# A diffusion backbone on 8 cores: when the first modulation columns are added, where the state tables are transposed, and in which order VectorE builds them

## The chip, the cores and the metric

The kernel runs as one launch on all 8 cores of one Trainium2 chip. Every core has its own engines: TensorE (PE, with its weight loads PEld), VectorE (DVE), ScalarE (ACT), GpSimd (POOL) and SyncE (SP), which issues most of the DMAs. The eight programs are the same; each core computes its own 128 latent and 16 context tokens, and for the state-space scan a part of everything that these need. The metric is the time of one execution on the device in microseconds (us), that of the slowest of the 8 cores.

## The reference

One trunk layer, once for 128 context tokens with the conditioning vector `c_ctx` and once for 1024 latent tokens with `c`. Cut to what matters here:

```python
def _adaln(cvec, w, b):
    m = jnp.dot(jax.nn.silu(cvec), w) + b            # 1024 -> 6 * 1024
    return [t[:, None, :] for t in jnp.split(m, 6, axis=-1)]

def _ssm_mixer(u, p, h0):                            # 32 groups of 16 channels, 64 complex states each
    ...
    for d in range(2):                               # forward and backward
        a_bar, b_bar = _discretize(...)              # a_bar = exp(a * dt), b_bar = (a_bar - 1) / a * b
        bu = jnp.einsum("gnp,blgp->blgn", b_bar, uc)
        ...
        _, h = lax.associative_scan(_combine, (..., bu), reverse=rev, axis=1)
        y = y + jnp.real(jnp.einsum("gpn,blgn->blgp", cmat, h))
    ...

def _layer(x, cvec, p, rows, h0):
    sh1, sc1, g1, sh2, sc2, g2 = _adaln(cvec, p["w_ada"], p["b_ada"])
    h = _rmsnorm(x, p["norm_mix"]) * (1 + sc1) + sh1
    proj = jnp.dot(h, p["w_in"])
    pool_out = _pool_mixer(proj[..., :D_POOL], p["pool_w"], p["pool_scale"], rows)
    ssm_out, finals = _ssm_mixer(proj[..., D_POOL:], p, h0)
    mix = jnp.dot(jnp.concatenate([pool_out, ssm_out], axis=-1), p["w_out"])
    x = x + g1 * mix.astype(x.dtype)
    h = _rmsnorm(x, p["norm_mlp"]) * (1 + sc2) + sh2
    f = jnp.square(jax.nn.relu(jnp.dot(h, p["w_mlp1"])))
    return x + g2 * jnp.dot(f, p["w_mlp2"]).astype(x.dtype), finals
```

## The kernel before, in words

All engines are programmed by hand: each runs its own list of instructions in order, and semaphores tie them together. An instruction that waits holds everything behind it on its engine. Every large weight goes through TensorE as a high and a low part (`w_hi`, `w_lo`), and so does the activation (`z_hi`, `z_lo`), so each product is three matmuls.

**Modulation.** The 1024 x 6144 matrix comes in 24 units of 1 MB through a ring of four buffers (`raw`, line 529); two units make one half `h`. For a half, PE runs 64 small matmuls (L1362), ACT copies the row out (`ada_row`, L732), PE transposes it to columns (`ada_turn`, L1369), and DVE adds the bias (`mods_out(h)`, L993). Up to half 5 the columns share one place in PSUM, so PE begins half `h` only when `mods_out(h - 1)` is done. Halves 0 and 1 give the scale `SCL[0]` (L1127), with which POOL multiplies every tile of x (`scaled(t)`, L622). Halves 2 and 3 give the shift, from which PE makes shift rows (`shift_padded` L1149, 32 matmuls at L1452, `cond_row` L1152, L1457) and ACT the two tensors `shift_all` (L789) that are added to each projection.

**Projection.** Nine tiles of 128 tokens (eight latent, one context). For each: x lands (`load_x`, SP, L540), POOL scales it, ACT makes `z_hi` (L745) and DVE `z_lo` (L1105), PE runs 24 matmuls of 512 columns (L1383 to L1385), DVE scales and shifts the result (`project_out`, L1097 and L1114). The row scale comes from ACT's `root(t)` (L737, L739) on a second copy of the tile (`x_by_token`, `load_x_rows`, SP, L534, two buffers: rows of tile t wait for `root(t - 2)`). In ACT's list `root(t + 1)` opens step t of the tile loop, `turned` follows, then `tile_hi(t + 2)`.

**Tables.** Powers of the state matrix (L1022 to L1059), then 18 small operations `squared_power` for its 16th, 32nd and 64th power (L1062 to L1067, 128 x 32 each, all operands in SBUF), which POOL reads late, near 127 us. Then tables in 8 quarters: `to_re` and `to_im` (into `to_state_t`) and `from_re`, `from_im` (into `from_state`, the same memory). DVE makes one with three operations (L1083 to L1085), with one operand in PSUM; POOL makes its own with three (L613 to L615), all in SBUF. `to_state_t` goes through PE transposes in 16 banks of four (`turn_tables`, L1425) and ACT copies (`turned`, L770), two banks in turn: the third transposed bank waits for the first copy. A `from` quarter q may be written only when bank 2q + 1 is transposed. The constant `TABLES` says which quarters DVE makes in which tile; `ADA_AT` says that PE runs halves 4 and 5 after tiles 2 and 4, and each one's transpose a tile later.

After the ninth tile come sums for the row scales (`near_sums`, L1379), the pooling mixer, states and scans, the output projection and the MLP, which take the rest of the span.

Of the kernel before, what the change touches and what calls it, by code (L numbers as in the profile page):

```python
# [20 lines left out]
ALU = mybir.AluOpType  # L21
ACT = mybir.ActivationFunctionType

P = 128
CORES = 8
D = 1024
KB = D // P
# [22 lines left out]
SH1, SC1, G1, SH2, SC2, G2 = range(6)  # L50
# [8 lines left out]
G_ORDER = list(range(G_DVE, G)) + list(range(G_DVE // 2, G_DVE)) + list(range(G_DVE // 2))  # L59
ADA_AT = {2: 4, 4: 5}  # L60

TABLES = (((0, 3), (0, 4)), ((0, 5), (0, 6)), ((0, 7), (1, 6), (1, 7)), ((2, 0), (2, 1)), ((2, 2), (2, 3)), ((2, 4), (2, 5)),
          ((2, 6), (2, 7)), (), ())
ADA_STATES = {8: 6}
CTX_AT = 2
N_SHARED = G - G_DVE + G_DVE // 2
# [15 lines left out]
V_C, V_MIX, V_MLP, V_OUT, V_PS, V_BADA, V_END = 0, 16, 24, 32, 40, 44, 92  # L82


def build(nc, vec, par, b_in, c_in, dskip, masks, sel, inv_count, ctx_mats, pool_w, x_tiles, x_rows, x_own, w_in_ssm, stream, y_out, state_out):
# [15 lines left out]
    def small(name, shape, dt=F32):  # L101
        n = 4
        for x in shape[1:]:
            n *= x
        n = (n + 31) // 32 * 32
        base[0] += n
        assert base[0] <= 224 * KBYTE, base[0] - 224 * KBYTE
        return at(name, shape, base[0] - n, dt)
# [70 lines left out]
    VEC = small("vectors_sb", [P, V_END])  # L179
    CV = small("cond", [P, KB, 32])  # L180
    MOD = small("mods", [P, 6, KB, 2])
    SCL = [small(f"scale{i}", [P, KB, 2]) for i in range(2)]
# [56 lines left out]
    s = type("Sems", (), sem)  # L239
# [470 lines left out]
    def _(act):  # L710
# [17 lines left out]
        def ada_out(h):  # L728
            act.wait_ge(s.ada_used, 2 * (h + 1))
            if h >= 2:  # L730
                act.wait_ge(s.ada_t, h - 1)
            S.activation(ROW[h % 2][:], ada_rows(h), ACT.Copy).then_inc(s.ada_row, 1)  # L732

        def root(t):

            act.wait_ge(xt_in[t % 2], 16 * (t // 2 + 1))
            S.activation(XT[t % 2][:], XT[t % 2][:], ACT.Square, accum_out=SSC[:, t:t + 1]).then_inc(s.sq, 1)  # L737
            act.wait_ge(s.sq, t + 1)
            S.activation(RSC[:, t:t + 1], SSC[:, t:t + 1], ACT.Sqrt, bias=EPSB[:], scale=1.0 / D).then_inc(s.root, 1)  # L739

        def tile_hi(t):
            act.wait_ge(s.z, t + 1)
            if t >= 2:
                act.wait_ge(s.pj_mm, t - 1)
            S.activation(ZH[t % 2][:], XR[t % 3][:], ACT.Copy).then_inc(s.z_hi, 1)  # L745
            if t < L:
                S.activation(ZP[:, :, :, t, :], XR[t % 3][:, :, 0:3 * NR].rearrange("p k (m r) -> p k m r", m=3), ACT.Copy).then_inc(s.near, 1)
            else:
                S.activation(ZC[:], XR[t % 3][:, :, 0:CTX_NEAR], ACT.Copy).then_inc(s.near, 1)
# [18 lines left out]
        def turned(i):  # L768
            act.wait_ge(s.wt_mm, i + 1)
            S.activation(WT[:, 2 * i:2 * i + 2].rearrange("p g c n -> p (g c n)"), PS[:, 6 + i % 2, :], ACT.Copy).then_inc(s.wt_ready, 1)  # L770
# [21 lines left out]
        for t in range(TILES):  # L792
            if t + 1 < TILES:
                root(t + 1)
            if 2 <= t < 6:
                for i in range(4 * t - 8, 4 * t - 4):
                    turned(i)
            if 1 <= t < TILES - 2:
                tile_hi(t + 2)
            if t in ADA_AT:  # L800
                ada_out(ADA_AT[t])
            if t == TILES - 1:
                act.wait_ge(s.st_mm, 1)
                S.activation(RSC[:, CTX_STAT:CTX_STAT + 1], PS[:, 3, 3 * P:3 * P + 1], ACT.Sqrt, bias=EPSB[:], scale=1.0 / D).then_inc(s.near_root, 1)
                act.wait_ge(s.wt_mm, 16)
                S.activation(RSB[:].rearrange("p m j r -> p (m j r)"), PS[:, 3, 0:3 * P], ACT.Sqrt, bias=EPSB[:], scale=1.0 / D).then_inc(s.near_root, 1)
# [108 lines left out]
        for n in range(PAIR_OUT, PAIR_UP):  # L915
            i = n - PAIR_OUT
# [48 lines left out]
    def _(dve):  # L965
# [11 lines left out]
        def then(ins):  # L977
            settled(post(ins))

        tt, ts, stt = V.tensor_tensor, V.tensor_scalar, V.scalar_tensor_tensor  # L980
# [8 lines left out]
        def mods_out(h):  # L989
            part, nh = ADA_PARTS[h // 2], h % 2  # L990
            dve.wait_ge(s.ada_t, h + 1)
            o = V_BADA + part * KB + 4 * nh
            tt(MOD[:, part, 4 * nh:4 * nh + 4, :], ada_columns(h).rearrange("p (t m) -> p t m", t=4)[:, :, 0:2],  # L993
               VEC[:, o:o + 4].unsqueeze(2).to_broadcast([P, 4, 2]), ALU.add).then_inc(s.mods, 1)
# [39 lines left out]
        then(tt(ZI[:], M3[:], RD[:], ALU.mult))  # L1034

        for n in (1, 2, 4):
            shape = [P, G, n]
            br, bi = (t[:, :, n:n + 1].to_broadcast(shape) for t in PW)
            lo, hi = slice(1, n + 1), slice(n + 1, 2 * n + 1)
            t0, t1 = (t[:, 0:G * n].rearrange("p (g n) -> p g n", n=n) for t in PT)  # L1040
            then(tt(pr[:, :, hi], pr[:, :, lo], br, ALU.mult))
            then(tt(t0, pi[:, :, lo], bi, ALU.mult))
            then(tt(pi[:, :, hi], pr[:, :, lo], bi, ALU.mult))
            then(tt(t1, pi[:, :, lo], br, ALU.mult))
            then(tt(pr[:, :, hi], pr[:, :, hi], t0, ALU.subtract))
            then(tt(pi[:, :, hi], pi[:, :, hi], t1, ALU.add))

        for c in range(2):
# [3 lines left out]
            V.tensor_copy(PFR[N:P, c], PW[c][N:P, :, L:0:-1]).then_inc(s.dve, 1)  # L1052
            count[0] += 4
        dve.wait_ge(s.dve, count[0])
        then(V.tensor_copy(AI[0][:, 1], pi[:, :, L]))
        V.tensor_copy(AR[0][:], pr[:, :, L]).then_inc(s.pow_ready, 1)
        dve.wait_ge(s.pow_ready, 1)
# [2 lines left out]
        def squared_power(i, signal=False):  # L1060
            a, b = AR[i][:], AI[i][:, 1]
            then(tt(AR[i + 1][:], a, a, ALU.mult))  # L1062
            then(tt(AI[i + 1][:, 0], b, b, ALU.mult))
            then(tt(AR[i + 1][:], AR[i + 1][:], AI[i + 1][:, 0], ALU.subtract))
            then(tt(AI[i + 1][:, 1], a, b, ALU.mult))
            then(ts(AI[i + 1][:, 1], AI[i + 1][:, 1], 2.0, None, ALU.mult))
            ins = ts(AI[i + 1][:, 0], AI[i + 1][:, 1], -1.0, None, ALU.mult)  # L1067
            if signal:
                ins.then_inc(s.a_pow, 1)
            else:  # L1070
                then(ins)

        for i in range(3):
            squared_power(i, i == 2)
        n_tab = [0]

        def table(out, c, first, second, p_re, p_im, op, ready, q):
# [25 lines left out]
        def tile_lo(t):  # L1103
            dve.wait_ge(s.z_hi, t + 1)
            tt(ZL[t % 2][:], XR[t % 3][:], ZH[t % 2][:].bitcast(F32), ALU.subtract).then_inc(s.z_lo, 1)  # L1105
# [14 lines left out]
            tt(lo[:, c], raw_of(w)[:, c], hi[:, c].bitcast(F32), ALU.subtract).then_inc(s.w_lo_v, 1)  # L1120


        dve.wait_ge(s.vec_in, 16)
        mods_out(0)
        mods_out(1)
        dve.wait_ge(s.mods, 2)
        stt(SCL[0][:], MOD[:, SC1], 1.0, VEC[:, V_MIX:V_MIX + KB].unsqueeze(2).to_broadcast([P, KB, 2]), ALU.add, ALU.mult).then_inc(s.scl, 1)  # L1127
        split_lo(W_SSM)
        tile_lo(0)
        split_lo(W_SSM + 1)  # L1130
# [19 lines left out]
        dve.wait_ge(s.sel_in, 16)  # L1150
        for cond in range(2):
            V.tensor_copy(CSEL[cond][:], SEL[:, cond:cond + 1].to_broadcast([P, P])).then_inc(s.csel, 1)  # L1152

        def from_re(q):
            dve.wait_ge(s.wt_mm, 2 * q + 2)
# [6 lines left out]
        for t in range(TILES):  # L1162
            if t:
                project_out(t)
            if 0 < t < TILES - 2:
                tile_lo(t + 2)
            for table_of, q in TABLES[t]:
                (to_re if table_of == 0 else to_im if table_of == 1 else from_re)(q)
            if t == 0:
                project_out(t)  # L1170
            if t - 1 in ADA_AT:
                mods_out(ADA_AT[t - 1])

        dve.wait_ge(s.near_root, 2)
        V.reciprocal(RSC[:, CTX_STAT:CTX_STAT + 1], RSC[:, CTX_STAT:CTX_STAT + 1]).then_inc(s.rinv, 1)
# [104 lines left out]
        for n in range(PAIR_OUT, PAIR_UP):  # L1280
            i = n - PAIR_OUT
# [29 lines left out]
        for n in range(PAIR_UP, PAIR_DOWN):  # L1311
            i = n - PAIR_UP
# [11 lines left out]
        for n in range(PAIR_DOWN, PAIRS):  # L1324
            i = n - PAIR_DOWN
# [22 lines left out]
    def _(pe):  # L1348
# [38 lines left out]
        def project(t, turns=()):  # L1387

            turns = list(turns)
            pe.wait_ge(s.z_lo, t + 1)  # L1390
            if t >= 3:
                pe.wait_ge(s.p2, t - 2)
            for k in range(KB):
                if t == 0 and k % 4 == 0:
                    pe.wait_ge(s.w_lo_v, k // 4 + 1)
                    pe.wait_ge(s.w_lo_g, k // 4 + 1)
                last = three(PS[:, 3 + t % 3, :], (ZH[t % 2][:, k, :], ZL[t % 2][:, k, :]), (WIH[:, k, :], WIL[:, k, :]), k == 0, k == KB - 1)
                if k % 2 == 0 and turns:
                    turn_tables(turns.pop(0))
                if t == TILES - 1 and k in (4, 6):  # L1400
                    turn_chunks(k // 2 - 2)
            last.then_inc(s.pj_mm, 1)
# [54 lines left out]
            mm(PS[:, 7 - cond, :], CSEL[cond][:], SHR[:], start=True, stop=True).then_inc(s.shb_mm, 1)  # L1457
        for t in range(TILES):
            if t >= 2:
                project(t, range(4 * t - 8, 4 * t - 4) if t < 6 else ())  # L1460
            if t in ADA_AT:
                pe.wait_ge(s.shb, 2)
                ada_half(ADA_AT[t])
            if t - 1 in ADA_AT:
                ada_turn(ADA_AT[t - 1])
# [201 lines left out]
        for n in range(PAIR_DOWN, PAIRS):  # L1667
            free_pair(n)
            for u in range(4):
                i, h = u // 2, u % 2  # L1670
# [149 lines left out]
```

## Time and profile before

| | us |
|---|---|
| median of 2 runs (406.12 and 411.39) | 408.75 |
| the profiled execution | 408.29 |
| its span on the slowest core (core 5) | 406.5 |
| spans of the cores 0 to 7 | 400.9, 402.8, 405.4, 405.5, 403.1, 406.5, 396.8, 403.4 |
| PE, DVE, ACT, POOL busy (share of the span) | 329.4 (81%), 298.4 (73%), 188.5 (46%), 150.9 (37%) |

Times in the profile are us from the start of a core's span. A row of the timeline gives start, duration, engine, source line, operation, destination, sources and shape; in square brackets stands how long the engine had been idle and what released it. PEclk is the granted clock of TensorE as a share of its full 2.4 GHz (1.00 is 2.4, 0.50 is 1.2 GHz); DMA is the busy share of the core's 16 DMA engines.

### The profile page before, as it was taken

The page shows a single profiled execution, that of the slowest core. Times are in us where ns is not written, and L with a number is a line of the kernel's source. Part 1 is how long each engine was busy: PE and PEld are TensorE (multiplying, and loading weights), DVE is VectorE, ACT ScalarE, POOL GpSimd, SP SyncE. Part 2 cuts the span into 40 slices and gives each one's busy share as a digit, 9 for nine tenths or more (in the row PEclk, how much of TensorE's full clock was granted, in tenths as well). Part 3 has the DMA queues.
Part 4 walks back from the last instruction along what each step waited for, and adds up shares of the span by engine and source line. Part 5 has one row for each costly group of instructions (what it writes and reads, how often), then busy time and mean ns, then how long its engine had stood idle before and what let it go on. Part 6 is the DMA issues. An engine that isn't in the chain of part 4 may idle for free.

```text
span 406.5 us, 8017 instructions; the slowest of 8 cores (396.8 to 406.5 us)
## 1 busy us (share of the span) xinstructions
PE 329.4 (81%) x3220; PEld 292.3 (72%) x3220; DVE 298.4 (73%) x568; ACT 188.5 (46%) x325; POOL 150.9 (37%) x191
## 2 busy tenths in 40 slices
PE   1344959598999999996466888689999998999992
PEld 1133833486787697985354788589999998999992
DVE  4848894679776496996996669908998985666724
ACT  4013143456350804695215857325756664545411
POOL 0009397679988522999998000000000000000000
PEclk9999968699899989999557999889999999999996
DMA  7999845898510305707988745897889887677101
GB/s 182 322 335 339 288 114 198 259 316 306 201 60 2 52 2 196 247 3 94 267 172 360 258 159 162 249 330 275 240 287 254 270 254 270 223 294 238 75 0 58
DMA packets 22740, 83.44 MB, mean 205 GB/s; under 512 B 6960, under 2 KB 11184, under 8 KB 14384
## 3 DMA queue, kind: packets, MB, share of 16 engines
q1 hardware_dynamic: 21952, 82.79, 64.0%
q8 instruction: 25, 0.41, 0.4%
q10 hardware_dynamic: 752, 0.15, 0.2%
q14 instruction: 11, 0.09, 0.1%
HBM read 79.95 MB, written 0.62 MB: 198 GB/s over the span
## 4 chain that ended last, share of the span: by engine, by line
PE 48%; DVE 21%; POOL 15%; ACT 6%; issue 5%; DMA 4%; DVEq 0%; ACTq 0%; POOLq 0%
PE psum L1608 23%; PE psum L1609 8%; PE psum L1362 3%; POOL states L409 2%; POOL states L412 2%; DVE w_lo L1120 2%; POOL fold_g L403 2%; PE psum L1383 2%; PE psum L1385 2%; POOL fold_g L404 2%; PE psum L1384 2%; DVE z_lo L1105 2%; DMA raw<-stream 2%; PE psum L1452 2%; DMA x_by_token<-x_rows 1%
## 5 line engine op out<-in xcount | busy, mean ns | idle before, releaser
L1120 DVE TENSOR_TENSOR w_lo<-raw,w_hi 128x2048 fp32r<-128x2048 f32 x36 | 82.5, 2291 | 27.2 <-ACT w_hi L766 27.2
L766 ACT ACTIVATE w_hi<-raw 128x2048 fp32r<-128x2048 f32 x36 | 68.7, 1912 | 24.2 <-PE psum L1609 20.5
L1608 PE MATMUL psum<-h_mlp,w_hi 128*128 128x288 f32 x256 | 64.9, 348 | 0.0
L1608 PE MATMUL psum<-hidden,w_hi 128*128 128x288 f32 x256 | 63.5, 342 | 1.4 <-DVE hidden L1309 1.4
L1609 PE MATMUL psum<-h_mlp,w_lo 128*128 128x144 f32 x256 | 59.5, 232 | 0.0
L1609 PE MATMUL psum<-hidden,w_lo 128*128 128x144 f32 x256 | 58.8, 230 | 0.0
L1362 PE MATMUL psum<-raw,cond 128*32 128x128 f32 x768 | 33.9, 347 | 27.5 <-DMA raw<-stream 14.0
L1362 PEld LDWEIGHTS psum<-raw,cond 128*32 128x32 f32 x768 | 28.3, 140 | 31.0 <-issue 24.5
L1609 PEld LDWEIGHTS psum<-h_mlp,w_lo 128*128 128x128 f32 x256 | 50.1, 196 | 0.0
L1608 PEld LDWEIGHTS psum<-h_mlp,w_hi 128*128 128x128 f32 x256 | 49.3, 193 | 0.2 <-issue 0.2
L1608 PEld LDWEIGHTS psum<-hidden,w_hi 128*128 128x128 f32 x256 | 48.3, 188 | 1.6 <-DVE hidden L1309 1.6
L1609 PEld LDWEIGHTS psum<-hidden,w_lo 128*128 128x128 f32 x256 | 49.1, 192 | 0.0
L1383 PE MATMUL psum<-w_in_hi,z_hi 128*128 128x512 f32 x72 | 32.3, 449 | 6.5 <-DVE z_lo L1105 6.5
L622 POOL TENSOR_TENSOR x<-x,scale 128x1024 f32<-128x1024 f32 x9 | 19.3, 2140 | 41.0 <-DVE scale L1127 28.5
L900 ACT ACTIVATE lo_sum<-psum 128x288 f32<-128x288 f32 x26 | 10.7, 411 | 48.6 <-PE psum L1609 48.6
L1384 PE MATMUL psum<-w_in_lo,z_hi 128*128 128x512 f32 x72 | 29.6, 411 | 0.0
L1385 PE MATMUL psum<-w_in_hi,z_lo 128*128 128x512 f32 x72 | 29.6, 411 | 0.0
L1258 DVE TENSOR_TENSOR gemm_sum<-lo_sum,psum 128x288 f32<-128x288 f32 x26 | 11.8, 452 | 20.1 <-ACT lo_sum L900 19.2
L732 ACT ACTIVATE ada_row<-psum 128x128 f32<-128x128 f32 x12 | 3.3, 277 | 49.7 <-PE psum L1362 49.6
L1105 DVE TENSOR_TENSOR z_lo<-x,z_hi 128x1024 fp32r<-128x1024 f32 x9 | 18.0, 2002 | 5.3 <-ACT z_hi L745 5.3
L1383 PEld LDWEIGHTS psum<-w_in_hi,z_hi 128*128 128x128 f32 x72 | 14.6, 203 | 10.1 <-DVE z_lo L1105 6.8
L833 ACT ACTIVATE states<-psum 64x256 f32<-64x256 f32 x64 | 14.8, 280 | 13.1 <-PE psum L1544 11.7
(299 smaller groups left out, 717.6 us busy)
## 6 DMA issues: line engine op xcount, KB each, us to landing
raw<-stream SPq DMA_DIRECT2D x63, 1024.0 KB, 6.7
x<-x_tiles SPq DMA_DIRECT2D x9, 512.0 KB, 12.9
x_by_token<-x_rows SPq DMA_DIRECT2D x9, 512.0 KB, 11.1
raw_in<-w_in_ssm SPq DMA_DIRECT2D x2, 1024.0 KB, 20.8
local<-kernels SPq DMA_DIRECT2D x8, 128.0 KB, 5.3
local<-kernels SPq DMA_DIRECT2D x16, 64.0 KB, 5.5
x_own_sb<-x_own SPq DMA_DIRECT2D x1, 576.0 KB, 6.5
y_out<-h_mlp_full SPq DMA_DIRECT2D x2, 288.0 KB, 2.2
```

Source lines behind the costliest of these rows:

```text
L622: GP.tensor_tensor(x, x, SCL[0][:, :, cond_of(t):cond_of(t) + 1].to_broadcast([P, KB, P]), ALU.mult).then_inc(s.z, 1)
L766: S.activation(split_bufs(w)[0], raw_of(w)[:], ACT.Copy).then_inc(s.w_hi, 1)
L833: S.activation(dst[f], columns[f].rearrange("p c (r e) -> p c e r", e=L), ACT.Copy).then_inc(s.s_ev, 1)
L1105: tt(ZL[t % 2][:], XR[t % 3][:], ZH[t % 2][:].bitcast(F32), ALU.subtract).then_inc(s.z_lo, 1)
L1120: tt(lo[:, c], raw_of(w)[:, c], hi[:, c].bitcast(F32), ALU.subtract).then_inc(s.w_lo_v, 1)
L1258: tt(SUM[n % 2][:], LOT[n % 2][:], pair_banks(n)[:, :, 0:OWN], ALU.add).then_inc(s.g_sum, 1)
L1362: last = mm(ada_rows(h)[32 * t:32 * t + 32, :], CV[:, 4 * kh + k, :], RAW[n % RING][:, k * 512 + t * P:k * 512 + (t + 1) * P], start=(kh = ...
L1383: mm(out, sh, mh, start=first, stop=False)
L1384: mm(out, sh, ml, start=False, stop=False)
L1385: return mm(out, sl, mh, start=False, stop=last)
L1608: mm(o[:, 0:HL], hi[:, c], rows[:, k, :], start=(first and k == k0), stop=(last and k == k1 - 1), skip_group_check=True)
L1609: ins = mm(o[:, 0:OWN], lo[:, c], rows[:, k, 0:OWN], start=False, stop=(last and k == k1 - 1), skip_group_check=True)
```

## The change

- DVE adds the columns of half 0 before the last step of the powers, and those of half 1, with the scale `SCL[0]`, right after the powers are copied out. Before, both came after the 18 squared powers.
- The 18 squared powers move behind the two `cond_row` copies, ahead of the tile loop.
- PE transposes and ACT copies the 16 banks of `to_state_t` in tiles 3 to 6, four in each, where it was tiles 2 to 5.
- DVE's tables are spread with at most two in a tile: tile 1 makes one where it made two, tile 2 two where it made three, and the `from` tables come one tile later.
- In the tile loop of DVE the columns of halves 4 and 5 come ahead of the tables of their tile, and no longer behind them.

```diff
-TABLES = (((0, 3), (0, 4)), ((0, 5), (0, 6)), ((0, 7), (1, 6), (1, 7)), ((2, 0), (2, 1)), ((2, 2), (2, 3)), ((2, 4), (2, 5)),
-          ((2, 6), (2, 7)), (), ())
+TABLES = (((0, 3), (0, 4)), ((0, 5),), ((0, 6), (0, 7)), ((1, 6), (1, 7)), ((2, 0), (2, 1)), ((2, 2), (2, 3)),
+          ((2, 4), (2, 5)), ((2, 6), (2, 7)), ())
...
-            if 2 <= t < 6:
-                for i in range(4 * t - 8, 4 * t - 4):
+            if 3 <= t < 7:
+                for i in range(4 * t - 12, 4 * t - 8):
                     turned(i)
...
         for n in (1, 2, 4):
+            if n == 4:
+                dve.wait_ge(s.vec_in, 16)
+                mods_out(0)
...
         dve.wait_ge(s.dve, count[0])
+        mods_out(1)
+        dve.wait_ge(s.mods, 2)
+        stt(SCL[0][:], MOD[:, SC1], 1.0, VEC[:, V_MIX:V_MIX + KB].unsqueeze(2).to_broadcast([P, KB, 2]), ALU.add, ALU.mult).then_inc(s.scl, 1)
         then(V.tensor_copy(AI[0][:, 1], pi[:, :, L]))
...
-        for i in range(3):
-            squared_power(i, i == 2)
...
-        dve.wait_ge(s.vec_in, 16)
-        mods_out(0)
-        mods_out(1)
-        dve.wait_ge(s.mods, 2)
-        stt(SCL[0][:], MOD[:, SC1], 1.0, VEC[:, V_MIX:V_MIX + KB].unsqueeze(2).to_broadcast([P, KB, 2]), ALU.add, ALU.mult).then_inc(s.scl, 1)
         split_lo(W_SSM)
...
             V.tensor_copy(CSEL[cond][:], SEL[:, cond:cond + 1].to_broadcast([P, P])).then_inc(s.csel, 1)
+        for i in range(3):
+            squared_power(i, i == 2)
...
             if 0 < t < TILES - 2:
                 tile_lo(t + 2)
+            if t - 1 in ADA_AT:
+                mods_out(ADA_AT[t - 1])
             for table_of, q in TABLES[t]:
                 (to_re if table_of == 0 else to_im if table_of == 1 else from_re)(q)
             if t == 0:
                 project_out(t)
-            if t - 1 in ADA_AT:
-                mods_out(ADA_AT[t - 1])
...
-                project(t, range(4 * t - 8, 4 * t - 4) if t < 6 else ())
+                project(t, range(4 * t - 12, 4 * t - 8) if 3 <= t < 7 else ())
```

## Rows read from the trace of the kernel before

**Rows 1.** Span and mean granted TensorE clock of each core.

```profile
core 2: 405.4 us, clock 0.926
...
core 5: 406.5 us, clock 0.924
```

**Rows 2.** PE's waits, core 5, by stretch: total us, times, longest.

```profile
PE psum L1362 <- DVE mods L993: 10.7, 2, 9.2
...
PE psum L1425 <- ACT to_state L770: 4.5, 1, 4.5
...
PE psum L1362 <- DVE mods L993: 2.8, 1, 2.8
```

**Rows 3.** Core 5, 20 to 29 us: first and last square, half 1.

```profile
20.79 0.19 DVE L1062 TENSOR_TENSOR a_re<-a_re 128x32 f32<-128x32 f32 x1
...
24.57 0.18 DVE L1067 TENSOR_SCALAR a_im<-a_im 128x32 f32<-128x32 f32 x1
...
24.97 3.64 PE L1362 MATMUL psum<-raw,cond 128*32 128x128 f32 x64 [9.23 <-DVE mods L993]
```

**Rows 4.** One DMA issue, 3.0 to 3.8 us: the fourth unit, us to landing.

```profile
raw<-stream SPq DMA_DIRECT2D x1, 1024.0 KB, 16.8
```

**Rows 5.** Core 5: length, busy PE, PEld, DVE, ACT, POOL, PEclk, DMA share, GB/s.

```profile
36.00:49.50 13.50, 13.48 (x48) 10.70 (x48) 10.41 (x9) 1.47 (x2) 7.11 (x4) 1.00 0.94 331
77.50:82.70 5.20, 5.13 (x17) 4.10 (x17) 1.92 (x4) 1.60 (x3) 0.99 (x1) 0.56 0.96 280
82.70:84.70 2.00, 2.00 (x66) 1.77 (x65) 1.15 (x2) 1.47 (x2) 0.64 (x1) 1.00 1.08 352
84.70:92.00 7.30, 7.30 (x40) 6.05 (x41) 7.09 (x8) 3.86 (x8) 6.99 (x6) 1.00 1.00 316
...
102.40:106.00 3.60, 3.52 (x64) 3.22 (x64) 3.53 (x5) 0.00 (x0) 3.44 (x3) 0.53 0.01 2
...
113.50:131.00 17.50, 17.50 (x90) 14.23 (x88) 13.16 (x21) 5.55 (x11) 14.91 (x23) 1.00 0.01 4
```

**Rows 6.** ACT's timeline, core 2: z_hi of tile 2 and row of half 3.

```profile
51.44 1.05 ACT L745 ACTIVATE z_hi<-x 128x1024 fp32r<-128x1024 f32 x1
...
55.45 0.26 ACT L732 ACTIVATE ada_row<-psum 128x128 f32<-128x128 f32 x1
```

**Rows 7.** The two cond_row copies on core 2: min, median, max ns.

```profile
L1152 DVE COPY cond_row<-sel_sb x2: 1092/1514/1937, 56.5 to 58.3; 128x128 f32<-128x128 f32 x2
```

**Rows 8.** The same two copies on core 1.

```profile
L1152 DVE COPY cond_row<-sel_sb x2: 215/215/215, 56.3 to 56.4; 128x128 f32<-128x128 f32 x2
```

**Rows 9.** Timeline of core 2, DVE and POOL, 46 to 69 us.

```profile
46.34 2.04 POOL L622 TENSOR_TENSOR x<-x,scale 128x1024 f32<-128x1024 f32 x1 [6.30 <-DMA x<-x_tiles]
...
56.44 1.90 POOL L622 TENSOR_TENSOR x<-x,scale 128x1024 f32<-128x1024 f32 x1
...
58.30 1.05 POOL L613 TENSOR_TENSOR table_tmp_g<-b_bar,pow_to 128x512 f32<-128x512 f32 x1
...
59.36 0.68 DVE L1083 TENSOR_TENSOR psum<-b_bar,psum 128x512 f32<-128x512 f32 x1
...
67.38 1.23 DVE L1105 TENSOR_TENSOR z_lo<-x,z_hi 128x1024 fp32r<-128x1024 f32 x1 [1.37 <-ACT z_hi L745]
```

**Rows 10.** Timeline of core 5, DVE and POOL, 145 to 150 us.

```profile
145.93 2.42 POOL L689 TENSOR_TENSOR d_diag<-d_skip,identity 16x512 f32<-16x512 f32 x2 [7.99 <-issue]
146.35 1.09 DVE L1191 TENSOR_TENSOR win_cols<-win_cols 128x192 f32<-128x192 f32 x1
...
149.28 0.29 DVE L1198 TENSOR_TENSOR win_rows<-win_cols 128x128 f32<-128x128 f32 x1
```

**Rows 11.** The first sums after the ninth tile, core 2.

```profile
L1379 PE MATMUL psum<-sums_diagonal,ones x2: 486/538/590, 127.2 to 127.6; 128*128 128x384 f32 x2
```

**Rows 12.** SP's timeline, core 5: issue of the rows of tile 3.

```profile
70.12 0.33 SPq L534 DMA_DIRECT2D x_by_token<-x_rows  x1
```

**Rows 13.** ACT's timeline, core 5: the square sum of tile 4.

```profile
85.73 1.06 ACT L737 ACTIVATE x_by_token<-x_by_token 128x1024 f32<-128x1024 f32 x1 [0.70 <-DMA x_by_token<-x_rows]
```

## The prediction

> **What bounds the kernel now.** I read four views in this order: the spans of the cores, PE's waits by stretch, the timelines of single engines up to 131 us, and busy time by stretch.
>
> The spans say which cores matter. Cores 2 and 5 are the slow ones, 405.4 and 406.5 us [rows 1]. The profiled execution took 408.29 us, so 1.8 us lie around the span of core 5. That execution is 0.5 us below the median of 408.75, inside the two runs shown (406.12 and 411.39), and I work against it.
>
> All that changes lies ahead of the near sums, which begin at 127.2 us on core 2 [rows 11] and at about 131 on core 5, where the stretch of the last tiles ends [rows 5]. No later instruction moves relative to them, and in the last tiles the DMA stands still (share 0.01 [rows 5]), so no transfer can be in the way there. From the near sums to the end it is then 405.4 - 127.2 = 278.2 us on core 2 and 406.5 - 131.0 = 275.5 on core 5. Core 2 has the longer tail, so it sets the limit once core 5 catches up. The question is only when the near sums begin.
>
> PE's waits on core 5 show what the change aims at: 9.2 us before half 1, 4.5 us for the first copy of a transposed bank, and 2.8 us before half 5 [rows 2].
>
> **Early columns.** PE's wait of 9.23 us ended at 24.97 [rows 3], so the transposed half 0 was ready near 15.7. DVE came to it only behind the 18 squares (20.79 to 24.75 us [rows 3], 0.22 each). After the change half 1 is limited by its second unit, which lands at about 3.3 + 16.8 = 20.1 [rows 4]. Half of 3.64 us [rows 3] remains then, so it ends at 21.9 and no longer at 28.6, 6.7 us earlier. DVE waits some 3 us in the two new places. Behind it stand copies of powers and the weight split, whose weights land later, so I cost this at nothing; without that cover it would be those 3 us.
>
> The gain does not travel whole. The third tile of x is what the next steps need, and the DMA runs at 0.94 of its time from 36 to 49.5 us [rows 5]. A load issued earlier into a full queue lands no earlier. On core 2 POOL gets this tile at 46.34 and takes 2.04 us [rows 9]. ACT's row of half 3 comes 4.0 us after the start of that tile's z_hi (51.44 to 55.45 [rows 6]): 46.3 + 2.0 + 4.0 = 52.4. Another 1.2 us for PE's transpose and DVE's columns make 53.6 for the shift columns. Before, the cond_row copies behind them began at 56.5 [rows 7]. So core 2 gains 2.8 us, with bounds of 0 (POOL's tile lands later by as much) and 6.7.
>
> **Banks one tile later.** 16 banks in four tiles before and after: the same work. PE's 4.5 us wait came because the first copy stood in ACT's list behind the square sum of tile 3, whose rows had not landed. One tile later it stands behind that of tile 4, rows that on core 5 were used at 85.73 [rows 13], 15.6 us after those of tile 3 were issued at 70.12 [rows 12]. If that issue moves forward by the early gain, the rows are there when PE comes to the banks. Gain: the PE wait, up to 4.5 us; loss at most the same wait one tile later. I take it as gone, since tile 3 itself comes late (below). POOL's from_im tables wait a tile longer for their banks and hold back its scaling of tiles 6 to 8; POOL is busy 14.9 of 17.5 us in the last tiles [rows 5], and tile 6 is needed only at 113.5, so 0 to 2 us, taken as 0. SP's loads of tile 6 and the units behind it wait for z_lo of tile 3, also moved, and they have time, since the DMA is idle from 102 us on [rows 5].
>
> **Columns of halves 4 and 5 ahead of tables.** The wait of 2.8 us goes, and half 5 then runs warm: 2.0 us as half 4 at clock 1.00, not 3.6 at 0.53 [rows 5]. Gain 2.8 + 1.6 = 4.4 us. Tables come 0.5 us later, in tiles that have room.
>
> **The squares.** They are the costly part. They leave a place where POOL was idle and enter one, from about 55 us, where POOL makes tables without pause. The two cond_row copies show what that means: 215 ns each on core 1 with POOL quiet [rows 8], 1092 and 1937 ns on core 2 [rows 7], where they lie under POOL's 1.90 us and 1.05 us operations at 56.44 and 58.30 [rows 9]. Additions with both inputs in SBUF show it too: 1.09 us beside POOL's 2.42 us, and 0.29 once it is free [rows 10].
>
> The Trainium skill ("SBUF — State Buffer", section "SBUF: two separate sides") says the same as a rule: VectorE, with two SBUF inputs or in a two-port mode, and GpSimd share a port pair under an exclusive lock for the whole instruction. The trace agrees (1937 against 215 ns); by the rule alone each square would wait out one POOL operation, the second rival below.
>
> Place and price on core 2: the shift columns at 53.6, two cond_row copies that each wait out a POOL operation bring the squares to 55.9. POOL's operations there follow each other every 1.3 us on the mean, the scaling included (eight from 55.1 to 65.5; two stand in [rows 9]). Lower bound: unhindered, 18 x 0.22 = 4.0 us, ending at 59.9. Two squares per POOL operation: 9 x 1.3 = 11.7, ending at 67.6. One per POOL operation: 18 x 1.3 = 23.4, ending at 79.3. Many of the squares depend on the one before, so POOL can often slip in, but not each time. I take the middle of the two hindered cases, rounded down, 72.
>
> **The sum.** After the squares DVE must do two tables, two projections and z_lo of tile 3 before PE can begin tile 3. On core 2 this took from 59.36 to 68.61, 9.25 us, of which 1.37 was a wait for z_hi [rows 9] that now is over: 7.9. So tile 3 begins at 72 + 7.9 = 79.9.
>
> From there to the near sums, by core 5: before, tile 3 began at 84.7 and the sums came at 131.0, 46.3 us [rows 5]. Take off 4.4 for half 5. Add the cold start of tile 3, since PE will have stood idle for some ten microseconds: as after the idle time before, clock 0.56 for 5.2 us [rows 5], a loss of 0.44 x 5.2 = 2.3. Add four banks more in these tiles: a tile with four takes 7.3, one without 17.5 / 3 = 5.8 [rows 5], so 1.5 to 1.8. That makes 46.3 - 4.4 + 2.3 + 1.8 = 46.0. Near sums on core 2: 79.9 + 46.0 = 125.9, which is 1.3 us earlier than before. Span 125.9 + 278.2 = 404.1; with 1.8 around it **406 us**. Core 5 has a tail shorter by 2.7 us and the same steps, so it ends ahead of core 2 unless its squares end that much later.
>
> **Rivals.**
>
> *The squares cost little* (POOL pauses, or gives way). Tile 3 then could begin at 59.9 + 7.9 = 67.8, and the gate is the first copy of a bank behind tile 4's square sum. On core 5, with the rows of tile 3 issued 4.8 us earlier (the middle of 2.8 and 6.7): 70.1 - 4.8 + 15.6 = 80.9 [rows 12, 13]. After that some 43.6 us remain (46.0 less the two banks that PE can turn before it needs the copy and their place in the tile): near sums at 124.5, and 275.5 + 1.8 behind them make 402. For it: a square is short, 0.19 us [rows 3], and may slip into the gap between two POOL operations. Against it: the waits of [rows 7].
>
> *Each square waits out a POOL operation.* Squares end at 79.3 or, without the scaling among them (18 x 1.13), at 76.2; tile 3 begins at 84 to 87, near sums at 130 to 133, and the time is 410 to 413. It decides from a last square at 73.2 on: 127.2 - 46.0 - 7.9. This is the one that ends above the time before. For it: both copies of [rows 7] waited. Against it: two squares that do not depend on each other can follow in one turn.
>
> *The change does not do what it says.* The third tile of x lands later by what was gained, and the wait for the first bank copy reappears in tile 4 at its old 4.5 us: 406 + 2.8, about 408 to 409.
>
> **How the numbers follow.** Forecast 0.5, with its own range 403 to 408.5; squares cheap 0.24; each square waiting 0.18; nothing gained 0.08. The predicted time is that of the first, 406. To leave out no more than 0.2 the range takes in both neighbours: 400.5 to 413. Faster or slower by 2% (about what a measurement of this kernel tells from no change) means below 400.1 or above 416.5. Only the low end of the cheap case reaches the first, 0.08, and only the long end of the second rival the other, 0.05; the rest is 0.87.
>
> **What would show it.** In the profile after: half 1 ending near 22 us; POOL's scaling of the third tile still at 45 to 47; shift columns on core 2 near 53.6; squares from 56 to about 72, many of 1 us and more; tile 3 on PE near 80 with a wait for z_lo; no wait before half 5 and clock 1.00 in it; near sums on core 2 near 126. Squares of 0.2 us throughout, or ending after 73, would make the prediction wrong to one side or the other; so would a third tile that lands 3 us earlier, or a wait for bank copies of several microseconds in tile 3.

## The result, and the profile after

The change makes the kernel faster by 1.1%: ratio of the changed kernel to the one before 0.989, 95% interval 0.987 to 0.991, medians 404.58 us (30 runs) and 408.58 us (29 runs). The profiled execution took 402.99 us, 5.3 us less than that of before. I forecast 406 with a range of 400.5 to 413, and no change that a 2% bound would tell; both hold. The profiled execution lies 3.0 us under the forecast.

In some executions, of the kernel before too, several cores show a mean granted clock near 0.88 instead of 0.94 and take up to 13 us longer behind the near sums; the ratios leave out the executions that this lengthened most, the medians do not, and so the experiments are read by the start of the near sums as well as by the ratio.

Spans of the cores, after:

```profile
core 2: 401.2 us, clock 0.931
...
core 5: 398.7 us, clock 0.940
```

Core 5 gained 7.8 us, core 2 4.2 us [rows 1]. The near sums on core 2 [rows 11] begin at 124.8, forecast 125.9:

```profile
L1380 PE MATMUL psum<-sums_diagonal,ones x2: 486/538/590, 124.8 to 125.2; 128*128 128x384 f32 x2
```

Over the eight cores they begin at 121.3 to 124.8 us, mean 122.8; before, at 118.6 to 131.1, mean 125.8. The mean moved by 3 us, the last core by 6. The cores now stand close together, and what holds them is the same on each: on all eight the near sums begin 45.6 to 46.6 us after the end of z_lo of tile 3, where it was 49.6 to 58.6 us before.

DVE on core 2, timeline, from the scale to z_lo of tile 3 (start, duration, engine, line, operation):

```profile
23.51 0.17 DVE L1060 SCALAR_TENSOR_TENSOR scale<-mods,vectors_sb 128x16 f32<-128x16 f32 x1
...
54.49 0.18 DVE L1148 COPY shift_padded<-mods 128x16 f32<-128x16 f32 x1
54.58 1.24 DVE L1151 COPY cond_row<-sel_sb 128x128 f32<-128x128 f32 x2
55.73 1.26 DVE L1068 TENSOR_TENSOR a_re<-a_re 128x32 f32<-128x32 f32 x1
57.03 0.19 DVE L1069 TENSOR_TENSOR a_im<-a_im 128x32 f32<-128x32 f32 x1
57.25 1.78 DVE L1070 TENSOR_TENSOR a_re<-a_re,a_im 128x32 f32<-128x32 f32 x1
...
71.84 0.18 DVE L1073 TENSOR_SCALAR a_im<-a_im 128x32 f32<-128x32 f32 x1
...
77.99 1.22 DVE L1109 TENSOR_TENSOR z_lo<-x,z_hi 128x1024 fp32r<-128x1024 f32 x1
```

The 18 squares now stand between 55.73 and 72.02 us, 16.3 us where they took 4.0 [rows 3]. Twelve of them take 0.93 us or more and six take 0.18 to 0.19. Twelve POOL operations end in that stretch, and each of the twelve long squares ends 0.03 to 0.06 us after one of them. On the other cores 10 or 11 squares are long, and as many POOL operations end: one square waits out each POOL operation, and the rest go through in 0.2 us behind one that has waited. POOL's side on core 2, timeline:

```profile
47.07 1.90 POOL L622 TENSOR_TENSOR x<-x,scale 128x1024 f32<-128x1024 f32 x1 [9.37 <-DMA x<-x_tiles]
...
57.02 1.96 POOL L622 TENSOR_TENSOR x<-x,scale 128x1024 f32<-128x1024 f32 x1
58.94 1.05 POOL L613 TENSOR_TENSOR table_tmp_g<-b_bar,pow_to 128x512 f32<-128x512 f32 x1
```

The 1.78 us square of 57.25 ends as POOL's 1.96 us scaling ends. The third tile of x is scaled at 47.07, no earlier than before [rows 9].

PE's waits on core 5 up to 130 us (total, times, longest):

```profile
PE psum L1384 <- DVE z_lo L1109: 16.1, 2, 8.3
...
PE psum L1363 <- DVE mods L993: 0.4, 1, 0.4
```

Of the waits of [rows 2] only 0.4 us for columns is left, and none for a bank copy. In their place PE waits 7.8 us of these 16.1 before tile 3, for z_lo behind the squares. Two stretches of core 2 (length, busy PE, PEld, DVE, ACT, POOL, PEclk, DMA share, GB/s), the start of tile 3 and half 5:

```profile
79.20:82.00 2.80, 2.73 (x9) 2.24 (x10) 2.66 (x6) 1.64 (x4) 1.77 (x1) 0.50 0.16 22
...
95.70:97.70 2.00, 2.00 (x66) 1.69 (x64) 1.33 (x3) 1.71 (x3) 1.92 (x2) 1.00 1.03 420
```

Tile 3 starts at clock 0.50, and half 5 takes 2.0 us at full clock, 3.6 before [rows 5].

### The profile page after: what moved, and what is told of

Its sections match the earlier page's. It is cut to its first block, busy times and chain, and to the rows that moved or that the text cites. A ratio compares the mean times of both kernels' runs of the same rounds, so it can differ in the third digit from the quotient of the medians.

```text
span 401.2 us, 8020 instructions; the slowest of 8 cores (397.3 to 401.2 us)
## 1 busy us (share of the span) xinstructions
PE 325.0 (81%) x3220; PEld 289.4 (72%) x3220; DVE 305.3 (76%) x568; ACT 188.8 (47%) x325; POOL 148.6 (37%) x191
## 4 chain that ended last, share of the span: by engine, by line
PE 51%; POOL 16%; DVE 14%; DMA 7%; issue 6%; ACT 4%; SPq 1%; DVEq 0%; POOLq 0%; ACTq 0%
PE psum L1609 23%; PE psum L1610 9%; DMA raw_in<-w_in_ssm 6%; PE psum L1384 3%; PE psum L1386 3%; PE psum L1385 3%; PE psum L1487 3%; POOL states L409 3%; POOL states L412 2%; DVE w_lo L1124 2%; POOL fold_g L403 2%; POOL fold_g L404 2%; PE psum L1426 2%; DMA raw<-stream 2%; PE psum L1594 1%
## 5 line engine op out<-in xcount | busy, mean ns | idle before, releaser
L1363 PEld LDWEIGHTS psum<-raw,cond 128*32 128x32 f32 x768 | 27.3, 138 | 21.0 <-issue 10.3
L1545 PE MATMUL psum<-u_chunks,to_state 128*128 128x155 f32 x128 | 19.7, 302 | 2.8 <-DVE states L1226 2.2
```

Of the source, the lines that this page charges most:

```text
L1363: last = mm(ada_rows(h)[32 * t:32 * t + 32, :], CV[:, 4 * kh + k, :], RAW[n % RING][:, k * 512 + t * P:k * 512 + (t + 1) * P], start=(kh = ...
L1545: last = mm(PS[:, state_bank(n), c * (ULAT + UROW):(c + 1) * (ULAT + UROW)], WT[:, g, c, :], UF[:, g, UPAD:], start=(c == 0), stop=True, s ...
```

## The experiments

All ratios are to the kernel before, measured in the same session. The near sums are those of the one profiled execution of each kernel, over the eight cores; the changed kernel was profiled twice (changed, after_again), and its means differ by 0.6 us.

| kernel | ratio (95%) | near sums: mean, last core |
|---|---|---|
| before | 1 | 125.8, 131.1 |
| changed | 0.989 (0.987 to 0.991) | 122.8, 124.8 |
| a_cols01 | 1.010 (1.004 to 1.017) | 126.4, 128.7 |
| a_banks | no interval (one run of 409.0 us; before 410.6) | 126.2, 128.9 |
| a_cols45 | 0.996 (0.990 to 1.003) | 122.7, 126.4 |
| a_squares | no interval (two runs, 411.8 and 414.0 us; before 410.6) | 127.4, 129.2 |
| u_cols01 | 0.991 (0.988 to 0.994) | 123.0, 124.8 |
| u_banks | 0.986 (0.982 to 0.990) | 120.2, 122.2 |
| u_cols45 | 0.989 (0.984 to 0.995) | 121.4, 121.6 |
| u_both | 1.002 (0.999 to 1.005) | 126.5, 127.2 |
| after_again | 0.996 (0.993 to 1.000) | 122.2, 123.7 |
| m_sq_wait | 0.990 (0.985 to 0.995) | 121.2, 124.8 |
| m_sq_wait_turn | 0.979 (0.974 to 0.984) | 116.2, 119.3 |
| m_turn_pool | 0.986 (0.984 to 0.989) | 115.6, 117.4 |

The theory under test: the early columns gain some microseconds up to the shift, the squares under POOL take them back, and the columns of halves 4 and 5 bring the rest. The rivals: the squares do not matter, or another part brings the gain.

**One part alone: the early columns (a_cols01).**

```diff
+            if n == 4:
+                dve.wait_ge(s.vec_in, 16)
+                mods_out(0)
...
         dve.wait_ge(s.dve, count[0])
+        mods_out(1)
+        dve.wait_ge(s.mods, 2)
+        stt(SCL[0][:], ...).then_inc(s.scl, 1)
         then(V.tensor_copy(AI[0][:, 1], pi[:, :, L]))
...
         for i in range(3):
             squared_power(i, i == 2)
-        dve.wait_ge(s.vec_in, 16)
-        mods_out(0)
-        mods_out(1)
-        dve.wait_ge(s.mods, 2)
-        stt(SCL[0][:], ...).then_inc(s.scl, 1)
```

> The kernel before with one part of the change: the columns of halves 0 and 1 and the scale are added early; the 18 squares follow right behind them, where POOL is idle, and not under POOL's tables. Theory (the early columns bring 2.8 us on core 2 and more on core 5, and the squares under POOL take most of it back): half 1 ends near 22 us, squares stay at 0.2 us, near sums on core 2 at 124 to 125, 405 to 406 us, ratio 0.990 to 0.994. Rival (the early columns bring nothing, because the third tile of x lands when it did): 408 to 409, ratio 0.998 to 1.002.

Neither: it is slower, 1.010, and the near sums come no earlier. DVE on core 2, and below it POOL:

```profile
26.58 1.78 DVE L1070 TENSOR_TENSOR a_re<-a_re,a_im 128x32 f32<-128x32 f32 x1
...
31.72 1.82 DVE L1073 TENSOR_SCALAR a_im<-a_im 128x32 f32<-128x32 f32 x1
33.46 1.48 DVE L1126 TENSOR_TENSOR w_in_lo<-raw_in,w_in_hi 128x1280 fp32r<-128x1280 f32 x1
```

```profile
26.51 1.81 POOL L628 TENSOR_TENSOR w_in_lo<-raw_in,w_in_hi 128x768 fp32r<-128x768 f32 x1 [2.74 <-ACT w_in_hi L766]
```

A square that starts just behind POOL's weight split waits it out. The squares take 9.0 us (24.58 to 33.54) and hold back DVE's weight split, and so the start of PE's first tile, 36.1 to 37.3 us on the eight cores where it was 35.1 to 36.0 before and is 30.6 to 33.0 with the whole change. On core 2:

```profile
36.13 0.80 PE L1384 MATMUL psum<-w_in_hi,z_hi 128*128 128x512 f32 x1 [14.82 <-DVE z_lo L1111]
```

Half 2 follows on PE 12 to 14 us behind that start, so the shift columns come at 56.2 to 59.5 us, on the mean 1.2 us later than before. The early scale itself set POOL going (first scaling at 21.87 us on core 2, 29.24 before), and so took away the place in which the squares were free. The near sums, 0.6 us later on the mean, are 0.15 of the 1.0%; the rest lies behind them and is not put down to the edit.

**One part alone: the squares (a_squares).** The loop of three `squared_power` moves behind the `cond_row` copies in the kernel before, nothing else.

> The kernel before with only the 18 squares moved behind the two cond_row copies; the columns of halves 0 and 1 stay in their place in the text and come up by the 4 us that the squares leave. Theory (each group of two squares waits out one POOL operation): squares end near 71 to 73 us on core 2, tile 3 starts near 80, the 2.8 us wait before half 5 stays, near sums on core 2 at 127 to 129, 408 to 410 us, ratio 0.998 to 1.005. Rival (the squares are hidden behind the wait for shift_all and tile 3 starts near 75): 405 to 407, ratio 0.991 to 0.997.

The squares end at 67.4 to 70.2 us and z_lo of tile 3 at 74.6 to 77.4, 3 to 5 us earlier than expected. The near sums on core 2, 128.2, come where the theory had them, but by another path: the wait before half 5 does not stay at 2.8 us but grows, to 5.4 us on core 5 and 6.1 on core 2. The scale is ready at 25 us here too and the third tile of x is scaled near 45: the columns come early just because the squares have left.

**Undone alone: the early columns (u_cols01).** The columns of halves 0 and 1 and the scale go back ahead of the weight splits; everything else as in the change.

> The changed kernel with the columns of halves 0 and 1 and the scale put back ahead of the weight splits, as in the text before; the squares stay behind the cond_row copies, so the columns come up by the 4 us that the squares left. Theory (what matters is that the squares are gone from there, and the third tile of x lands near 45 us in any case): scale near 25 us and not 23, POOL's scaling of the third tile and the shift columns where the change has them (44 to 47, 52 to 54), ratio to the kernel before within 0.003 of the changed kernel's in the same runs. Rival (the early columns are worth their 2 us): near sums 2 us later than with the change, ratio 0.004 to 0.006 above it.

In the trace the theory holds: scale at 24.7 to 25.8 us, shift columns at 52.7 to 54.7, near sums 123.0 against 122.2 and 122.8 in the two profiles of the changed kernel. The ratio does not bear it out: 0.991 is 0.005 below that of the changed kernel in the same session (after_again), more than the 0.003 allowed, but away from the rival. Writing these columns earlier brings nothing that can be seen; taking the squares out of their way does.

**One part alone: banks and tables (a_banks), columns of halves 4 and 5 (a_cols45).** Each is the part of the diff, alone.

> The kernel before with the banks turned in tiles 3 to 6 and the tables spread as in the change, nothing else. Theory (PE's wait of 4.5 us for the first bank copy goes and tile 3 starts no earlier than its z_lo allows): the wait on to_state falls under 1 us, near sums 1 to 3 us earlier, 406 to 407.5 us, ratio 0.993 to 0.998. Rival (the wait only moves to tile 3, behind the square sum of tile 4): a wait on to_state of 3 to 5 us in tile 3, 408 to 409, ratio 0.998 to 1.003.

> The kernel before with the columns of halves 4 and 5 ahead of the tables of their tile, nothing else. Theory (the wait of 2.8 us before half 5 goes and half 5 runs at full clock, 1.6 us less): near sums 4 to 4.5 us earlier, 404 to 405 us, ratio 0.988 to 0.991. Rival (the last tiles wait for DVE's tables anyway, so the time comes back as a wait in tiles 5 to 8): 407.5 to 409, ratio 0.997 to 1.001.

PE's waits on core 5, 60 to 130 us, a_banks and then a_cols45:

```profile
PE psum L1425 <- ACT to_state L770: 6.3, 1, 6.3
```

```profile
PE psum L1425 <- ACT to_state L770: 3.4, 1, 3.4
```

In a_banks the rival holds: the wait for the first bank copy moves to tile 3, behind the square sum of tile 4, and is longer there (4.5 in [rows 2]) and longer than the rival's 3 to 5 us. But the wait before half 5 is gone on core 5 in it as well (0.7 us at most on any core), although the columns still stand behind the tables. In a_cols45 the near sums come 3.1 us earlier on the mean, less than the 4.0 to 4.5 expected; its ratio cannot be told from no change. On the mean of the near sums this part alone brings as much as the whole change (122.7 and 122.8); only its last core is later (126.4 against 124.8).

**Undone alone, and both (u_cols45, u_banks, u_both).** From the changed kernel, the columns of halves 4 and 5 go back behind the tables; or the banks go back to tiles 2 to 5 with the old `TABLES`; or both.

> The changed kernel with the columns of halves 4 and 5 put back behind the tables of their tile. Theory (they bring 4.4 us of the near sums, in full): a wait of 2 to 3 us before half 5, half 5 at the lower clock, near sums at 126 to 129 us, ratio to the kernel before 0.998 to 1.003. Rival (they bring half or less, since DVE's tables are spread evenly now): near sums at 123 to 126, ratio 0.988 to 0.994.

> The changed kernel with the banks back in tiles 2 to 5 and the tables spread as before. Theory (PE's wait for the first bank copy would lie in tile 2, under the wait for the squares, and cost nothing, and one tile of banks less follows the squares): near sums 0 to 2 us earlier than with the change, ratio to the kernel before 0.983 to 0.990. Rival (the move of the banks is worth PE's old wait): near sums 2 to 4 us later than with the change, ratio 0.993 to 0.999.

> The changed kernel with both the banks and tables and the columns of halves 4 and 5 put back; early columns and the place of the squares stay. Theory (the spread tables and the early columns each take away the same wait before half 5, so that undoing one alone costs nothing): the wait before half 5 is back with 2 to 5 us, half 5 at the lower clock, near sums 3 to 5 us later than with the banks alone put back (119 to 122 there), ratio to the kernel before 0.993 to 1.000. Rival (neither takes it away): no such wait, ratio 0.984 to 0.989.

PE's waits on core 2, 60 to 130 us, u_cols45, u_banks and u_both in turn:

```profile
PE psum L1384 <- DVE z_lo L1109: 8.0, 1, 8.0
```

```profile
PE psum L1384 <- DVE z_lo L1109: 5.6, 1, 5.6
PE psum L1426 <- ACT to_state L770: 2.5, 1, 2.5
```

```profile
PE psum L1426 <- ACT to_state L770: 4.8, 1, 4.8
PE psum L1363 <- DVE mods L993: 3.6, 1, 3.6
```

My theory of u_cols45 falls: without the reordered columns there is no wait before half 5, and the ratio is that of the change; the near sums, 121.4, are earlier than either guess. DVE's timeline on core 5 of u_cols45, the last table of the tile and then the columns:

```profile
91.55 0.69 DVE L1089 TENSOR_TENSOR to_state_t<-to_state_t,psum 128x512 f32<-128x512 f32 x1
92.27 0.17 DVE L993 TENSOR_TENSOR mods<-psum,vectors_sb 128x8 f32<-128x8 f32 x1
```

Tile 4 ends on PE at that time, so the columns are just ready. Only with both undone is the wait back, 3.6 us, the near sums are 4.3 us later than in after_again (126.5 against 122.2) and 6.3 later than in u_banks (3 to 5 expected), and the ratio is 1.002. On core 2 of u_both DVE is busy without a gap from z_lo of tile 3 to these columns (76.6 to 97.6 us), with seven tables and a copy of powers in between; in u_cols45 five tables stand there, and the columns come at 91.7. The banks are not in DVE's list, so of the two things that go back together it is the tables that delay the columns. The spread tables and the reordered columns each remove the same wait, and the forecast credited it to one part alone.

What the parts are worth is read from the end of z_lo of tile 3 to the near sums, on the mean of the cores: 49.9 us in u_both, 44.5 in u_banks, 45.9 in the changed kernel. The wait and the slower half 5 behind it cost 5.4 us; the later banks, with the spread tables, cost 1.4.

u_banks also bears on the banks, though their move and the spread tables were not tried apart. Their old wait would lie beside the wait for z_lo (5.6 + 2.5 us, against one wait of 8.5 in after_again), so moving them gains nothing, and the near sums are 2.0 to 2.5 us earlier without the move. The 1.4 us of this that lie behind z_lo of tile 3 are near the 1.5 to 1.8 us at which the forecast priced four more banks there. The ratios, 0.986 and 0.989, do not tell the two kernels apart.

**The changed kernel once more (after_again).**

> The changed kernel itself, for comparison on the same chip. Squares end at 68 to 72 us, tile 3 starts at 75 to 79, no wait before half 5, near sums at 121 to 125, ratio to the kernel before 0.986 to 0.991.

Near sums, squares (68.2 to 70.9 us) and waits are where they were. The ratio, 0.996, is less of a gain than the 0.986 to 0.991 expected and than the 0.989 of the 30 runs, and their intervals do not meet. Only one of these executions was profiled (403.75 us), so where the others lost time is not shown; a difference of 0.007 between ratios of different sessions tells nothing here.

**The squares where POOL is idle (m_sq_wait).**

```diff
-        mods_out(1)
-        dve.wait_ge(s.mods, 2)
-        stt(SCL[0][:], ...).then_inc(s.scl, 1)
         then(V.tensor_copy(AI[0][:, 1], pi[:, :, L]))
...
+        for i in range(3):
+            squared_power(i, i == 2)
+        mods_out(1)
+        dve.wait_ge(s.mods, 2)
+        stt(SCL[0][:], ...).then_inc(s.scl, 1)
         n_tab = [0]
...
             V.tensor_copy(CSEL[cond][:], ...).then_inc(s.csel, 1)
-        for i in range(3):
-            squared_power(i, i == 2)
```

> The changed kernel with the 18 squares put into DVE's wait for half 1, ahead of the columns of half 1, where POOL has nothing to do yet. Theory (the squares under POOL set the start of tile 3, and once they are gone the copy of the first bank, behind the square sum of tile 4, sets the pace): squares of 0.2 us, scale near 25 us, z_lo of tile 3 near 69 and not 79, but PE waits 5 to 9 us for to_state in tile 3; near sums 0 to 2 us earlier than with the change, ratio to the kernel before 0.983 to 0.990. Rival (the squares were the only limit): near sums on most cores 4 us or more earlier than with the change, ratio 0.978 or less. Second rival (the squares were never in the way): near sums where the change has them, tile 3 near 79.

As the theory had it, in size too. All squares take 0.18 or 0.19 us (21.32 to 25.3 on core 2), z_lo of tile 3 is done at 68.8 and not 79.2, and the near sums come at 121.2 on the mean, against 122.2 and 122.8 in the two profiles of the changed kernel, with the last core no earlier than there; the ratio, 0.990, is that of the change. The 10 us turned into another wait. PE's waits on core 2, and ACT's timeline:

```profile
PE psum L1426 <- ACT to_state L770: 8.7, 1, 8.7
```

```profile
80.84 1.06 ACT L737 ACTIVATE x_by_token<-x_by_token 128x1024 f32<-128x1024 f32 x1 [8.56 <-DMA x_by_token<-x_rows]
...
82.23 1.06 ACT L770 ACTIVATE to_state<-psum 128x512 f32<-128x512 f32 x2
```

ACT stands still for 8.56 us for the rows of tile 4, and the bank copies that PE needs are in its list behind them.

**Copies ahead of the square sum (m_sq_wait_turn).**

```diff
-            if t + 1 < TILES:
-                root(t + 1)
             if 3 <= t < 7:
                 for i in range(4 * t - 12, 4 * t - 8):
                     turned(i)
+            if t + 1 < TILES:
+                root(t + 1)
```

> The kernel m_sq_wait with the four bank copies of a tile ahead of the square sum of the next tile in ACT's list. Theory (then only the landing of x limits): no wait for to_state above 1 us, tile 5 starts 4 to 5 us after its x lands near 78, near sums at 117 to 121 us, ratio to the kernel before 0.972 to 0.980. Rival (DVE's tables or POOL become the limit in tiles 5 to 8): near sums at 122 to 124, ratio 0.983 to 0.988.

This beats both kernels: 0.979, median 398.61 us, near sums at 116.2 on the mean. The waits for to_state shrink to 3.3 us in two on core 2, the longer 2.1, where none above 1 us was expected. POOL on core 2:

```profile
76.58 1.91 POOL L622 TENSOR_TENSOR x<-x,scale 128x1024 f32<-128x1024 f32 x1 [1.07 <-DMA x<-x_tiles]
...
86.58 1.91 POOL L622 TENSOR_TENSOR x<-x,scale 128x1024 f32<-128x1024 f32 x1
...
96.61 1.90 POOL L622 TENSOR_TENSOR x<-x,scale 128x1024 f32<-128x1024 f32 x1
```

Now POOL scales these tiles every 10.0 us, with two tables between, and from the second of them on does not wait for x.

**POOL's tables spread (m_turn_pool).**

```diff
-            for q in ((0, 1) if t == 5 else (2, 3) if t == 6 else (4,) if t > 6 else ()):
-                from_im(q + t - 7 if t > 6 else q)
-        from_im(6)
+            if t >= 5:
+                from_im(t - 5)
+        for q in (4, 5):
+            from_im(q)
...
-        from_im(7)
+        for q in (6, 7):
+            from_im(q)
```

> The kernel m_sq_wait_turn with POOL's from_im tables spread: one behind each scaling of tiles 5 to 8, two ahead of the diagonal sums and two behind them. Theory (in m_sq_wait_turn POOL makes two tables between the scalings of tiles 5, 6 and 7, which come 10.0 us apart, and PE waits for them): scalings 5 to 8 come 5 to 8 us apart, near sums 2 to 4 us earlier than there (114 to 119), at 111 to 116, ratio to the kernel before 0.967 to 0.975. Rival (DVE's tables or the rows of x limit as well): near sums at 115 to 118, ratio 0.976 to 0.981.

The scalings come 5.5 to 8 us apart, as wanted, but the near sums gain only 0.6 us on the mean, no more than two profiles of one kernel differ, and no time is won, 0.986 against 0.979 in another session. The part behind the near sums is longer in the profile, 277 to 285 us against 274 to 280. One wait there has a new cause. DVE's waits on core 5, 112 to 175 us, m_turn_pool, then m_sq_wait_turn:

```profile
DVE u_near L1188 <- POOL u_chunks L676: 6.6, 1, 6.6
```

```profile
DVE u_near L1186 <- PE psum L1487: 4.5, 1, 4.5
```

POOL's tables end no earlier (at 116.7 and 115.9 us), so what follows them on POOL, the fills of `u_chunks`, does not move up with PE. Whether this wait is all that makes the part longer was not tried.

## Why the prediction was right, and where it was not

- **Early columns.** Half 1 ended at 22.3 us on core 2 (forecast 21.9), and the third tile of x came when the DMA brought it, 47.07 (forecast: as before, 46.3), although its load was issued at 22.76 and not at 28.45. The shift columns came at 54.5, forecast 53.6; the 0.7 us of the landing are most of that. The third tile is the limit only after the change. Before, ACT's z_hi of that tile stood behind the row of half 2, which ended 2.0 to 4.9 us after the tile was scaled (51.55 against 48.38 on core 2); now the two come within 1.0 us of each other on every core. The gain on core 2, 2 us, was that of the squares leaving, not of the new place of the columns (u_cols01).
- **The squares.** The step that carries the forecast. Last square at 72.0, forecast 72: twelve of 18 waited, between nine (two per POOL operation) and all 18. The mechanism was right, the exact place was luck: no row gave the middle of the two cases, and on the other cores the squares ended at 68.2 to 70.0. One row was misread: in [rows 8] POOL was not quiet. On core 1 one POOL operation ended at 56.37 and the next began at 56.45, and the two copies of 215 ns stand directly behind a copy of 1.13 us that had waited, as the six short squares do. That POOL is the cause is shown by m_sq_wait, where the same 18 come every 0.22 us, and by a_cols01, where three squares of 1.7 to 1.8 us stand beside POOL operations of 1.8 to 1.9.
  The Trainium skill ("SBUF — State Buffer", section "SBUF: two separate sides") has the loser of the port pair blocked for the whole of the other's instruction; the runs agree for the twelve (0.93 to 1.78 us against 0.19), and the last section tells of the six.
- **The sum.** z_lo of tile 3 ended at 79.2 (forecast 79.9), and from there to the near sums it took 45.6 us (forecast 46.0, with a cold start of 2.3; measured, 2.8 us at 0.50 and a partly cold 4.5 us at 0.89, 1.9 lost). The part behind was 276.4 us on core 2, not 278.2: I took it as fixed, and from core to core and run to run it is not. That is 1.8 of the 3.0 us by which the profiled execution undercuts the forecast; the rest is 1.1 in the near sums and rounding.
- **The banks.** I costed them as "the PE wait, up to 4.5 us" and took the wait as gone. It is gone from the trace, but the move is not what gained: u_banks shows 2.5 us of it left beside the wait for z_lo, and earlier near sums. This step failed; what the move brought was the term for four more banks, which I did count (1.8 us; measured 1.4, the spread tables included).
- **Columns of halves 4 and 5.** "Gain 2.8 + 1.6 = 4.4 us" was 1.0 us too small (5.4 us from u_both to u_banks, behind z_lo of tile 3) and wrong in cause: the spread of the tables, for which I counted nothing, removes the same wait by itself (u_cols45, a_banks). The sum came out because a wait is removed once, by whichever part.
- **Nothing gained, the third rival.** I gave it 0.08 for the whole change. Its size fits the early part: u_both, which is early columns and squares without the rest, has its near sums at 126.5, before 125.8. Its cause is only half seen there: the wait for a bank copy stays (4.8 us on core 2), but the third tile is scaled when it was before (45.4 to 46.0 us; before 45.0 to 46.6) and the shift columns come some 3 us earlier; what takes this back is the squares and the wait before half 5.
- **Squares cheap, the first rival.** Its gate is what m_sq_wait shows: tile 3 early, and the copy of the first bank behind the square sum of tile 4 (403.16 us, I had worked out 402).

## What to carry to other kernels

Before moving small VectorE operations whose operands are all in SBUF, look at what GpSimd does at the new place: 4 us of squares became 16 us beside GpSimd, and moving work that starts GpSimd earlier can spoil the old place too. When a change has several parts, undo each alone and then together: two parts here remove the same wait, and each can be undone alone without loss. When a wait goes, read the lists of the other engines for what stands ahead of the next item needed; here, once the squares were out of the way, the order of two items in ScalarE's list brought as much again as the whole change (4.6 us between the medians of m_sq_wait and m_sq_wait_turn).

## What the runs showed of the hardware that was not expected

A square beside POOL does not wait each time: of the 18 squares under POOL on core 2 twelve took 0.93 to 1.78 us and six took 0.18 or 0.19, each of the six directly behind one that had waited. On all eight cores the number of squares that waited is that of the POOL operations that ended meanwhile, 10 to 12. POOL seems to be held up as well: its table operation at 51.20 on core 2 took 2.12 us, where others of the kind take 1.27, while DVE's z_lo ran beside it from 50.10 to 52.21.
